# Forming the feed-forward input by multiplying with the root, and running the first two up-projection chunks by quarters

### Which function is being tuned?

```python
def rms_norm(x, g):
    return x * rsqrt(mean(x * x, -1) + 1e-6) * g

def layer(x, mem):
    x = x + rms_norm(hybrid_mixer(rms_norm(x, ln_mix_pre)), ln_mix_post)
    a = memory_cross_attention(rms_norm(x, ln_mem_q), rms_norm(mem, ln_mem_kv))   # ends in o @ wo
    x = x + rms_norm(a, ln_mem_post)
    h = rms_norm(x, ln_ffn_pre)
    return x + rms_norm(conv_ffn(h), ln_ffn_post)

def conv_ffn(h):            # 2048 -> 2 * 5632 -> 5632 -> 2048
    u = causal_dwconv(h @ w_up, w_conv) + b_conv      # three taps along the tokens
    a, b = split(u, 2)
    return (gelu(a) * b) @ w_down
```

### What does the change do?

The rooted norm factor of the attention is not inverted. VectorE multiplies the old residual `res` by the root (`root5`), adds the output that ScalarE has meanwhile weighted (`y_weighted`, tile by tile during the output projection), and so holds the new residual times the root. `X1` is formed from it: ScalarE writes the weighted high part tile by tile straight from `res`, VectorE the low part straight from `res` too. The norm ahead of the feed-forward takes the root out again through a scaled epsilon (`eps5`). GpSimd divides the root out of `res` later (`res_scaled`), beside the first four pairs. The last tile's square is made on VectorE. The first two up-projection chunks run together by quarters of the input, with a quarter of the squares' sum behind each; their results leave before the factor `rstd` is known. In the feed-forward loop the order on ScalarE and VectorE is regrouped by pairs. In all seven norms the mean and epsilon are done within ScalarE's root, which reads the sums itself, except in the sixth, where VectorE does them. The loops of the output projection on VectorE, ScalarE and GpSimd are written out. Some semaphores of the mixer are merged under one name; this part is not shown.

```diff
+        root5, eps5 = part(34576, T), part(34832, T)
...
             for j in range(2, 4):
                 chunk(M_WO + j, one, X2)
             loop(M_WO + 4, 3, X2)
-            y_norm(1)
-
-
-            chunk(M_UP, one, X1, (14, 16))
-            sumsq(msq, "res_sq", 9, "norm_mm")
-            for j in range(1, 4):
+            pe.wait_ge(sem("y_acc"), 33)
+            pe.matmul(sm[:, 5, 0:T], cc("ones128"), acc, start=True, stop=False)
+            pe.wait_ge(sem("last_sq"), 1)
+            pe.matmul(sm[:, 5, 0:T], cc("ones128"), sq[:, 1, :], start=False, stop=True).then_inc(sem("norm_mm"), 1)
+
+            for q in range(4):
+                pe.wait_ge(sem("stream_split"), 12 + q + 1)
+                for c in range(2):
+                    m = M_UP + c
+                    if q == 0:
+                        pe.wait_ge(prod_out, m - R_OFF - 1)
+                    if q % 2 == 0:
+                        pe.wait_ge(lo_done, 2 * m + q // 2 + 1)
+                    w = wsplit[(2 * m + q // 2) % 4]
+                    for k in range(4 * q, 4 * q + 4):
+                        pe.matmul(bank[:, m % 2, :], w[:, 0, k % 8, :], X1[:, k, :], start=k == 0, stop=False,
+                                  skip_group_check=True)
+                    for k in range(4 * q, 4 * q + 4):
+                        mm = pe.matmul(bank[:, m % 2, T:2 * T], w[:, 1, k % 8, :], X1[:, k, 0:T], start=False,
+                                       stop=k == 15, skip_group_check=True)
+                    if q == 1 and c == 0:
+                        mm.then_inc(half_used, 1)
+                    elif q == 3:
+                        mm.then_inc(half_used, 1 + c)
+                pe.wait_ge(sem("res_sq"), 9 + q)
+                for k in range(4 * q, 4 * q + 4):
+                    mm = pe.matmul(sm[:, 5, 0:T], cc("ones128"), msq[:, k, :], start=k == 0, stop=k == 15)
+                if q == 3:
+                    mm.then_inc(sem("norm_mm"), 1)
+            for j in range(2, 4):
                 chunk(M_UP + j, one, X1)
             loop(M_UP + 4, 21, X1)
...
             def std(k):
 
-                act.wait_ge(sem("norm_var"), k)
-                act.activation(rstd[:, :], rstd[:, :], ACT.Sqrt).then_inc(sem("norm_std"), 1)
+                act.wait_ge(sem("norm_mm"), k)
+                act.activation(rstd[:, :], sm[:, 5, 0:T], ACT.Sqrt, bias=small[:, 391:392], scale=1.0 / D) \
+                   .then_inc(sem("norm_std"), 1)
...
-            loop(M_WO, 4)
-            std(5)
+            def y_weighted(k):
+
+                act.activation(yT[:, k, :], yT[:, k, :], cp, scale=vv("ln_mem_post", k)).then_inc(sem("y_weighted"), 1)
+
+            for j in range(KT):
+                position(M_WO + j, one)
+                if j:
+                    act.wait_ge(sem("y_sq"), 16 + j)
+                    y_weighted(j - 1)
+            act.wait_ge(sem("norm_mm"), 5)
+            act.activation(root5, sm[:, 5, 0:T], ACT.Sqrt, bias=small[:, 391:392], scale=1.0 / D) \
+               .then_inc(sem("norm_std"), 1)
+            y_weighted(KT - 1)
             for q in range(4):
                 act.wait_ge(sem("res_ready"), 4 + q + 1)
                 for k in range(4 * q, 4 * q + 4):
-                    mm = act.activation(yT[:, k, :], res[:, k, :], cp, scale=vv("ln_ffn_pre", k))
-                mm.then_inc(sem("h_ready"), 1)
-                act.wait_ge(sem("h_ready"), 9 + q)
-                act.activation(X1[:, 4 * q:4 * q + 4, 0:T], yT[:, 4 * q:4 * q + 4, :], cp).then_inc(sem("stream_high"), 1)
+                    act.activation(X1[:, k, 0:T], res[:, k, :], cp, scale=vv("ln_ffn_pre", k)).then_inc(sem("res_high"), 1)
                 act.activation(msq[:, 4 * q:4 * q + 4, :], res[:, 4 * q:4 * q + 4, :], ACT.Square).then_inc(sem("res_sq"), 1)
-            std(6)
 
             w2, b0 = VEC_AT["ffn_conv_w"][0] + 176, VEC_AT["ffn_conv_b"][0]
-            for first, count, g in ((0, 8 // PAIR_STEP, gA), (4, (FT - 8) // PAIR_STEP, gB)):
+            def ffn_group(i, first, g, head):
+
+                def inner_high(p):
+
+                    act.wait_ge(sem("ffn_product"), i * PAIR_STEP + (2 * first + p + 1))
+                    gt = slice(p, p + 1) if head else bass.ds(i * PAIR_STEP + p, 1)
+                    act.activation(g[:, gt, 0:T], gtmp.unsqueeze(1), cp).then_inc(sem("g_high"), 1)
+
+                at = lambda k, v: i * (2 * PAIR_STEP * k) + v
+
+                def last_tap(p, s):
+                    j = 4 * first + 2 * p + s
+                    col = lambda w: vec[:, w + j:w + j + 1] if head else vec[:, bass.ds(i * (2 * PAIR_STEP) + (w + j), 1)]
+                    act.wait_ge(sem("ffn_scaled"), at(1, j + 1))
+                    act.activation(ub[:, p % 2, s, :], rawu[:, s, :], ACT.Identity, bias=col(b0), scale=col(w2)) \
+                       .then_inc(sem("ffn_last_tap"), 1)
+
+                def gelu(p):
+                    act.wait_ge(sem("ffn_tap"), at(2, 2 * (4 * first + 2 * p + 1)))
+                    act.activation(ub[:, p % 2, 0, :], ub[:, p % 2, 0, :], ACT.Gelu_apprx_tanh).then_inc(sem("ffn_act"), 1)
+
+                for p in range(PAIR_STEP):
+                    m = M_UP + 4 * first + 2 * p
+                    high(m + 2, 0, at)
+                    if p:
+                        inner_high(p - 1)
+                    cross_out(m, at, 0)
+                    high(m + 2, 1, at)
+                    if head and p == 0:
+                        cross_out(m + 1, at, 1)
+                        high(m + 3, 0, at)
+                        act.wait_ge(sem("norm_var"), 1)
+                        act.activation(rstd[:, :], rstd[:, :], ACT.Sqrt).then_inc(sem("norm_std"), 1)
+                        last_tap(p, 0)
+                        high(m + 3, 1, at)
+                        gelu(p)
+                        last_tap(p, 1)
+                        continue
+                    last_tap(p, 0)
+                    high(m + 3, 0, at)
+                    cross_out(m + 1, at, 1)
+                    gelu(p)
+                    high(m + 3, 1, at)
+                    last_tap(p, 1)
+                inner_high(PAIR_STEP - 1)
+
+            ffn_group(0, 0, gA, True)
+            for first, count, g in ((2, 8 // PAIR_STEP - 1, gA[:, PAIR_STEP:, :]), (4, (FT - 8) // PAIR_STEP, gB)):
...
+                    ffn_group(i, first, g, False)
...
+            pool.memset(small[:, 391:392], EPS).then_inc(sem("eps_set"), 1)
...
             sum_quarters(yT, "res_sq", 5, "quarter_sums")
             pool.wait_ge(sem("prod_out"), M_WO - R_OFF)
             pool.memset(acc, 0.0).then_inc(sem("y_acc"), 1)
-            with pool.Fori(0, 4) as i:
-                for j in range(4):
-                    y_tile(1, i * 4, j, i * 4 + (M_WO + j - R_OFF + 1), yT[:, bass.ds(i * 4 + j, 1), :])
-
-            for first, rounds, g in ((0, 8 // PAIR_STEP, gA), (4, (FT - 8) // PAIR_STEP, gB)):
+            for j in range(KT - 1):
+                y_tile(1, 0, j, M_WO + j - R_OFF + 1, yT[:, j:j + 1, :])
+
+            def ffn_products(i, first, g, head):
+
+                for p in range(PAIR_STEP):
+                    pair = 2 * first + p + 1
+                    pool.wait_ge(sem("ffn_act"), i * PAIR_STEP + pair)
+                    pool.wait_ge(sem("ffn_tap"), i * (4 * PAIR_STEP) + 4 * pair)
+                    pool.tensor_tensor(gtmp, ub[:, p % 2, 0, :], ub[:, p % 2, 1, :], MUL).then_inc(sem("ffn_product"), 1)
+                    pool.wait_ge(sem("ffn_product"), i * PAIR_STEP + pair)
+                    pool.wait_ge(sem("g_high"), i * PAIR_STEP + pair)
+                    gt = slice(p, p + 1) if head else bass.ds(i * PAIR_STEP + p, 1)
+                    pool.tensor_tensor(g[:, gt, T:2 * T], gtmp.unsqueeze(1), g[:, gt, 0:T].bitcast(f32), SUB) \
+                        .then_inc(sem("g_split"), 1)
+                    pool.wait_ge(sem("g_split"), i * PAIR_STEP + pair)
+                    if head:
+                        if p == 0:
+                            pool.wait_ge(sem("root5_inverted"), 1)
+                        pool.tensor_tensor(res[:, 4 * p:4 * p + 4, :], res[:, 4 * p:4 * p + 4, :], bc(root5, 4), MUL) \
+                            .then_inc(sem("res_scaled"), 1)
+
+            ffn_products(0, 0, gA, True)
...
             def inv_std(k):
 
-                dve.wait_ge(sem("norm_mm"), k)
-                mark(ts(rstd[:, :], sm[:, 5, 0:T], 1.0 / D, EPS, MUL, ADD), "norm_var", k)
                 dve.wait_ge(sem("norm_std"), k)
                 link(dve.reciprocal(rstd[:, :], rstd[:, :]))
 
...
-            loop(M_WO, yT)
-            inv_std(5)
-            for q in range(5):
-                if q < 4:
-                    res_quarter(q, 1, yT, "ln_mem_post")
-                if q:
-                    low_quarter(X1, yT, q - 1, "stream_high", 13, "stream_split")
-            inv_std(6)
+            for j in range(KT):
+                position(M_WO + j, one, yT[:, j:j + 1, :])
+                if j == KT - 1:
```

(149 more changed lines are left out.)

43 lines of the change are left out of this document (10 added, 33 removed).

### What did one profiled run look like?

The page is one execution under the profiler, slowest core; times in us unless marked ns, Lnnn a source line. Parts: engine busy times, 40 slices in busy tenths (PEclk is TensorE's granted clock), DMA queues, the critical chain, the costliest instruction groups (busy, mean ns, idle before and its releaser), DMA issues.

```text
span 2297.2 us, 38500 instructions
## 1 busy us (share of the span) xinstructions
PE 2209.8 (96%) x13968; PEld 1933.5 (84%) x13968; DVE 1548.1 (67%) x1862; ACT 1154.6 (50%) x1570; POOL 249.6 (11%) x244
## 2 busy tenths in 40 slices
PE   5999999999999999999999999969999999999996
PEld 4888888788888888888788888858888888888885
DVE  6875547656676666676776544558777777776665
ACT  4452244445555555555444443446655655655553
POOL 0132100000000000005110000411111111111110
PEclk9999999999999999999999999989999999999998
DMA  6543343443565555576555542625555555555553
GB/s 213 184 144 113 110 135 131 140 136 127 173 203 190 187 188 191 188 245 205 173 186 187 188 154 93 200 75 195 195 186 188 188 190 183 195 166 189 188 188 124
DMA packets 115550, 392.53 MB, mean 171 GB/s; under 512 B 12832, under 2 KB 21280, under 8 KB 115072
## 3 DMA queue, kind: packets, MB, share of 16 engines
q1 hardware_dynamic: 115168, 390.06, 51.6%
q10 hardware_dynamic: 288, 1.17, 0.1%
HBM read 389.07 MB, written 2.10 MB: 170 GB/s over the span
## 4 chain that ended last, share of the span: by engine, by line
PE 90%; DVE 7%; ACT 2%; issue 1%; DMA 0%; POOL 0%; DVEq 0%; POOLq 0%; ACTq 0%
PE bank L857 39%; PE bank L866 20%; PE bank L422 9%; PE bank L427 5%; PE sm L857 3%; PE bank L967 3%; PE sm L460 2%; PE sm L866 2%; PE bank L970 1%; DVE part L1716 1%; PE bank L390 1%; PE sm L550 1%; DVE part L1707 1%; PE sm L443 1%; PE sm L1006 1%
## 5 line engine op out<-in xcount | busy, mean ns | idle before, releaser
L1716 DVE TENSOR_TENSOR part<-part,part 128x1024 fp32r<-128x1024 f32 (+1 forms) x788 | 999.1, 1276 | 435.8 <-ACT part L1071 420.5
L1071 ACT ACTIVATE part<-part 128x1024 fp32r<-128x1024 f32 (+1 forms) x788 | 827.1, 1051 | 451.8 <-PE bank L866 268.7
L857 PE MATMUL bank<-part,part 128*128 128x512 f32 x3968 | 962.3, 393 | 19.6 <-issue 14.2
L857 PEld LDWEIGHTS bank<-part,part 128*128 128x128 f32 x3968 | 728.4, 189 | 160.9 <-issue 14.5
L866 PEld LDWEIGHTS bank<-part,part 128*128 128x128 f32 x3968 | 511.8, 191 | 28.4 <-DVE part L2217 6.8
L866 PE MATMUL bank<-part,part 128*128 128x256 f32 x3968 | 518.5, 282 | 6.2 <-DVE part L2217 6.2
L422 PE MATMUL bank<-part,part 128*128 128x512 f32 (+1 forms) x1120 | 272.2, 391 | 10.3 <-DVE part L1805 8.3
L422 PEld LDWEIGHTS bank<-part,part 128*128 128x128 f32 x1120 | 201.3, 189 | 53.4 <-issue 10.5
L1375 ACT ACTIVATE part<-bank 128x256 f32<-128x256 f32 x228 | 87.2, 382 | 255.8 <-PE bank L857 246.1
L2198 DVE TENSOR_TENSOR part<-bank,part 128x256 f32<-128x256 f32 (+1 forms) x236 | 99.7, 422 | 118.5 <-ACT part L1375 111.9
L427 PEld LDWEIGHTS bank<-part,part 128*128 128x128 f32 x1120 | 147.3, 194 | 9.4 <-issue 3.3
(11 more groups left out here) (303 smaller groups left out, 1447.8 us busy)
## 6 DMA issues: line engine op xcount, KB each, us to landing
part<-in_w_up SPq DMA_DIRECT2D x176, 512.0 KB, 4.6
part<-in_w_g SPq DMA_DIRECT2D x128, 512.0 KB, 4.3
part<-in_w_dn SPq DMA_DIRECT2D x64, 512.0 KB, 3.5
part<-in_w_out SPq DMA_DIRECT2D x32, 512.0 KB, 4.4
part<-in_w_mk SPq DMA_DIRECT2D x32, 512.0 KB, 4.5
part<-in_w_mv SPq DMA_DIRECT2D x32, 512.0 KB, 4.6
part<-in_w_q SPq DMA_DIRECT2D x32, 512.0 KB, 3.8
part<-in_w_o SPq DMA_DIRECT2D x32, 512.0 KB, 4.5
```

Source lines behind the costliest of these rows:

```text
L857: mm = pe.matmul(dst, w[:, 0, k, :], x[:, k0 + k, :], start=start and k == 0, stop=stop and k == n - 1, skip_group_check=True)
L1071: act.activation(wsplit[(2 * m + h) % 4][:, 0, 0:n, :], raw[:, m % 2, h, 0:n, :], cp) .then_inc(sem("hi_done"), 1)
L1716: tt(w[:, 1, 0:n, :], raw[:, m % 2, h, 0:n, :], w[:, 0, 0:n, :].bitcast(f32), SUB).then_inc(sem("lo_done"), 1)
```

### How fast was the old version?

| What | Value |
| --- | --- |
| Time, median of 3 runs | 2303.01 us (2298.92 to 2303.06) |
| The profiled execution: time, span | 2298.95 us, 2297.2 us |
| TensorE (PE) busy | 2209.8 us, 96% of the span |
| VectorE (DVE), ScalarE (ACT), GpSimd (POOL) busy | 1548.1, 1154.6, 249.6 us |
| Mean granted TensorE clock | 0.989 |
| Longest wait of TensorE between 1490 and 1570 us | 14.2 us, ahead of the first up-projection chunk |
| TensorE busy from 1515 to 1530 us; its granted clock there | 2.1 of 15 us; 0.50 |
| TensorE busy from 1700 to 2000 us | 300.0 of 300 us |
| VectorE, ScalarE, GpSimd busy in the same 300 us | 234.4, 176.8, 41.4 us |
| A reciprocal of the norm (VectorE), x7 | 1.75 us each |

### What was predicted before the run?

TensorE waits where the change acts and bounds the rest of the feed-forward. From about 2301.5 us, 13 us won at the gap and 0.8 at two norms, less 0.5 for GpSimd, gave 2288.5 us, range 2283 to 2296.

### Did it help?

About level: a run takes 0.25% less time than it did.

The changed kernel takes 2292.9 us in the median of 8 runs (2291.47 to 2297.02), the kernel before 2301.2 us beside it. The ratio is 0.9975, with a 95% interval of 0.9965 to 0.9985: about 5.8 us faster, where the prediction's sum had about 13. The span of the profiled execution is 2290.5 us. The time lies within the stated range, but most of the forecast gain is missing.

The account below looks back on a forecast made before the run.

Parts of the forecast that it names:

- the prediction's sum: Whole kernel: 13 us won at the gap before the feed-forward, 0.8 at norms, 0.5 lost to GpSimd; 2301.5 to 2288.5 us.
- without the reciprocal, and with the residual formed in two passes, TensorE starts 9 us earlier: Between output projection and up-projection: the shorter path readies the first quarter near 1518.8 us; first products were at 1527.9.
- after its first quarter TensorE seldom waits, and the low clock at the start costs 2 us: First two up-projection chunks: VectorE delivers quarters in time; chunks and squares take 11.1 + 7.1 us, plus 2 us for clock.
- GpSimd's four large multiplications beside VectorE cost 0.5 us: Feed-forward: GpSimd's four large multiplications running beside VectorE were set against the gain at 0.5 us.
- the removed mean and epsilon on VectorE gives 0.8 us, half at the first norm and half at the last: First and last norm: the removed VectorE step of 0.42 us lies on the path at both, another 0.8 us won.
- the regrouped order of the loop costs nothing: Rest of the feed-forward: TensorE-bound and fully busy, VectorE at 78%, so regrouping the pairs should cost nothing.
- the strongest way to the other side: Feed-forward pairs: late low parts make TensorE wait 0.4 us in each of 44, 17.6 us, about 2307 us; slower: 0.04.

### Why was the prediction right about the gap and wrong about the sum?

**The main cause of the outcome.** The change gains 12.7 us where TensorE used to sit idle and gives 7.0 us back right behind it: from the last cross term of the output projection to the third up-projection chunk it takes 29.6 us instead of 42.2, and from there to the last cross term of the down-projection 731.1 us instead of 724.1. TensorE's weight loads wait 6.8 us in the first pairs of up-projection chunks, where they waited for nothing before. 4.8 of these come from the four 128x1024 multiplications on GpSimd that take the root out of the residual: without them the waits are 2.0 us and the way between the two cross terms is 4.5 us shorter, with fills that only write in their place the waits are also 2.0, and with each multiplication done twice 11.9. Put alone into the old kernel, four such multiplications cost it 7.4 us between the two cross terms.

**Step: without the reciprocal, and with the residual formed in two passes, TensorE starts 9 us earlier.** Right. From the last cross term to the first up-projection products it was 1527.90 - 1509.57 = 18.3 us and is 1517.51 - 1508.43 = 9.1 us.

**Step: after its first quarter TensorE seldom waits, and the low clock at the start costs 2 us.** Right. After TensorE's idle time the granted clock was 0.50, its lower level, from 1515 to 1520 us, 0.70 on average to 1525 and 1.00 from then on; no further wait is on record up to the third chunk. Both chunks and the sum of squares take 1537.99 - 1517.51 = 20.5 us, against 11.1 + 7.1 = 18.2 us at full rate, so the clock cost 2.3 us. 13 us were forecast for this place and 12.7 came.

**Step: GpSimd's four large multiplications beside VectorE cost 0.5 us.** This is the step that failed, a term of the sum that was mis-sized: it is 4.8 us of waits, and 4.5 us of time between the two cross terms. The kind of collision was seen and its size was taken too small. The argument was that VectorE is busy only 78% of the time there. But a multiplication of 2.5 us holds an operation of VectorE for its whole length (a low part takes 3.29 us instead of 1.22), and it comes at the point of the pair where TensorE needs the next low part or the next free bank. The 22% of idle time lie elsewhere in the pair and some of them are VectorE's waits for ScalarE, as at 1585.37 us in the changed kernel, where it had waited 2.31 us and was then held for another 2.2. The Trainium skill, page SBUF — State Buffer, section Who interferes with whom, says that the pair of ports shared by the two engines is an exclusive lock and no splitting of bandwidth. The trace agrees: the low part at 1562.87 us, started 0.3 us behind a multiplication, ended 1.1 us after it, nearly its whole length alone (1.22). In these rows only operations with two operands in SBUF were held: an addition that reads PSUM and one tile took 0.41 us beside a multiplication, a scaling that reads two tiles 2.15 instead of 0.43 us.

**What the prediction did not have at all.** Another 2.0 us of waits stand ahead of the fifth chunk, which the sum put at nothing. In the first pair the norm factor, its reciprocal, two scalings, the taps, the root's inversion (1.75 us) and a low part follow each other on VectorE before it empties the bank. With the inversion left out too, 1.4 us were left, so its removal is worth only 0.6 us: the low part then came at the same time as GpSimd's product of the pair, which took 1.71 instead of 0.74 us, and ScalarE waited for that product before it read the bank.

**Step: the removed mean and epsilon on VectorE gives 0.8 us, half at the first norm and half at the last.** Right at the last, wrong at the first. From the last cross term to the start of the root it was 2280.00 - 2275.93 = 4.1 us and is 2272.43 - 2269.11 = 3.3 us (3.3 to 3.7 in five more profiles with this code), so this half gave 0.8 us where 0.4 was forecast. At the first norm nothing is won. These are ScalarE's rows at the start of the kernel before and then of the changed one:

```profile
1.74 1.28 ACT L1061 ACT_TABLE_LOAD   x1 [1.74 <-PEq L2467]
11.39 3.89 ACT L1061 ACTIVATE part<-part 128x1024 f32<-128x1024 f32 x4 [8.37 <-DMA part<-in_xT]
...
21.56 0.42 ACT L1056 ACTIVATE rstd<-rstd 128x256 f32<-128x256 f32 x1 [2.95 <-DVE rstd L1701]
```

```profile
10.96 1.28 ACT L1087 ACT_TABLE_LOAD   x1 [10.96 <-DMA part<-in_xT]
12.26 3.90 ACT L1087 ACTIVATE part<-part 128x1024 f32<-128x1024 f32 x4
...
21.64 0.47 ACT L1081 ACTIVATE rstd<-sm,small 128x256 f32<-128x256 f32 x1 [2.30 <-PE sm L444]
```

The table load of 1.28 us used to run while the input was on its way; now it comes after the input has landed, on the path. The changed kernel has a new wait (for the epsilon) ahead of ScalarE's first operation. That this wait moved the load is argued from the two traces and was not tried alone. Its cost is that the root starts 21.64 - 10.96 = 10.7 us after the input (10.6 to 11.0 in five more profiles with the new wait) instead of 21.56 - 11.39 = 10.2 (10.2 in one more without it).

**Step: the regrouped order of the loop costs nothing.** Right, the first pair excepted, and with it fell the strongest way to the other side, a wait in each of the 44 pairs. Behind the first pairs the changed kernel has no wait in the up-projection, and TensorE is busy 220.0 of 220 us from 1800 to 2020 us, as before.

**The sum.** 12.7 gained, 7.0 given back, 0.5 lost at the first norm and 0.8 gained at the last make 6.0 us, by the two traces; the measured ratios of 0.9975 and 0.9984 are 5.8 and 3.7 us of 2300. The stages ahead, whose code is nearly the same, moved by more than that: the output projection ended between 1508 and 1515 us in the profiles of these kernels. What moves them was not pursued. The prediction's own terms, 12.9 and 0.8 won and 0.5 lost from 2301.5, make 2288.3 and not 2288.5 us, and a wait in each of the 44 pairs (17.6 us more) gives about 2306 and not 2307; neither slip matters.

### What carries over to other kernels?

Work moved onto GpSimd because it "has time" is not free while VectorE works on two operands in SBUF beside it: price it at its full length against the next thing that TensorE needs from VectorE, and ask in which part of the kernel VectorE has waits of that length. A share of idle time over a stage is no answer to that. Where a change defers work out of a gap, follow it to where it lands and count it there, with the first pass of the pipeline apart from its steady state. And look at where the table loads run: a new wait ahead of an engine's first operation seems to have brought a table load onto the path here that had been hidden behind a transfer.

### What did the runs show of the hardware that was not expected?

The hold works both ways. GpSimd's first multiplication took 3.24 us, the others 2.39 to 2.50; it had started beside a low part that ended 1.0 us later. GpSimd's own products of 128x256 took 0.74 us alone and 1.71 us where a low part had started 0.1 us before them (1559.35 and 1559.45 us). A fill of 128x2048, which reads nothing, took 1.80 to 1.82 us in all four places.

A wait of TensorE can cost more than its length. With the multiplications doubled, its products waited 1.6, 2.4, 0.8, 0.7, 1.7 and 2.7 us between 1550 and 1596 us. The granted clock from 1545 to 1600 us was 0.92. Behind the wait of 2.4 us sixteen products took 5.31 us instead of 3.82, and behind that of 2.7 us eight took 3.78 us instead of 2.09. With four multiplications, waits of 1.6, 0.2, 0.5, 0.5 and 2.6 us in the same stretch left the clock at 1.00 and the products behind the last at 2.09 us.
